# Two 64-row halves in place of a gather for four gate tiles, and a new order around the gates

## The chip, the cores and the metric

The kernel runs on the 8 cores of one Trainium2 chip. Each core computes 128 of the 1024 frames and gets a window of up to 1024 frames that ends with its own. The metric is the device time of the slowest core in microseconds (us); the time before is the median of three runs. The profile is one execution, shown for its slowest core.

## What is computed

One layer of a hybrid streaming block. Cut to the part around the change:

```python
h = rms_norm(x, norm_pre_mix)
lru_u, lru_y, q, k, v, g_lru_pre, g_attn_pre = split(h @ w_in)     # 1280, 1280, 1024, 256, 256, 1024, 1024
u = causal_depthwise_conv(lru_u, conv_w) + conv_b                  # 4 taps
ub = u.reshape(B, S, 16, 80)                                       # 16 blocks of 80 channels
r = sigmoid(einsum("bsnc,ncd->bsnd", ub, w_rg) + b_rg)
i = sigmoid(einsum("bsnc,ncd->bsnd", ub, w_ig) + b_ig)
log_a = -8 * r * softplus(-lru_lambda); a = exp(log_a)
b = sqrt(-expm1(2 * log_a)) * (i * u)
lru_h = scan(h_t = a_t * h_(t-1) + b_t)
merged = sigmoid(g_lru_pre + ..) * ((lru_h * gelu(lru_y)) @ w_lru_br) \
       + sigmoid(g_attn_pre + ..) * (window_attention(q, k, v) @ w_attn_br)
x = x + rms_norm(merged @ w_out)
x = x + rms_norm(swiglu(rms_norm(x)))                              # d_ff 2816
```

## The kernel before

The 1280 channels of the recurrent branch are ten tiles of 128 (KR = 10), each over 1024 frames. The blocks of 80 channels do not line up with the tiles, so tile j of the gates needs its own channels and some of its neighbours. In four tiles (MIXED = 1, 3, 6, 8, here the straddling tiles) these are the first 64 channels of tile j+1 and the last 64 of tile j-1. In the other six (NEAR) they are 32 channels.

Matmul operands are float32 split into a high part (written by ScalarE) and a low part (written by VectorE); a product is three matmuls: high by high, high by low, low by high. Weights come in **units** of 512 KB (a gate unit 256 KB). SyncE loads them in the order of the list `UNITS` into three raw slots; a load waits until the unit three places earlier has its low part. `hi_upto` (ScalarE, line 788) and `lo_upto` (VectorE, line 1052) write the two parts into five split slots; ScalarE waits until TensorE is done with the unit five places earlier. Units of gl1, ga0 and ga1 are multiplied unsplit in float32 (line 507) and cost ScalarE and VectorE nothing.

The loop runs over the tiles, s = 0 to 9. In step s TensorE projects tile s (`in_proj`, line 461, 48 matmuls into banks 0 and 1), multiplies two units of the core's own frames (`own_unit`, 12 matmuls of lines 495 to 497; q0, q1, y0, y1 in turn), and then the gates of tile s-2 (`gates`, line 490: 24 matmuls for a straddling tile, 16 for another). VectorE takes the projection out of PSUM (`input_out`, line 1114), makes three taps of the convolution (line 1121, after ScalarE's first tap, line 814) and the low part of the result (line 1126), and then serves tile s-2: `gated_input` (line 1130), `amplitude` (lines 1136 and 1139) and `recur` (the scan, line 1147, and the copy of the core's own frames, which sets `h_kept`). ScalarE makes the high part of the convolution (`conv_hi`, line 822), `rate` (line 829), `decay` (836), `input_gate` (841), `decay_half` (846), and the square root `gate_root` (851) with a table load before it and another after it. `own_out` (line 856) takes a finished own block out of PSUM. Where unit splits stand between these is set by the lists `LO_AT` and `HI_AT`, four places a step: `HI_AT[s][2]` stands between `decay_half` and `gate_root`, and holds the gate unit of tile s-1.

GpSimd's `mix(j)` copies the neighbour channels of tile j, by DMA from `uc_hl` (the split convolution, three tiles deep) to `mix_hl`: two transfers of 512 KB for a straddling tile (lines 399, 400), three or six small ones for the others (line 405). It waits until the gates of tile j-1 are done, because there is one `mix_hl`. `gates(j)` waits for it.

After the loop the order is written out by hand: TensorE runs y2 0 and 1, `turn_queries`, gl0 0 and 1, the gates of tile 8, gl0 2 and 3, the gates of tile 9, and then the scores of the four attention groups (64-row matmuls) with units of gl1, ga0 and ga1 between them. VectorE makes softmax (`softmax_in`, `softmax_out`), the recurrences of tiles 8 and 9 and the branch gates (`gate_out`, line 1156), up to the last `gate_out(3)`, and goes on to the low part of the first lru unit. The lru, attention and output projections follow, then the feed-forward part, whose loads wait for the last lru unit.

Of the kernel before, what the change touches and what calls it, by code (L numbers as in the profile page):

```python
# [20 lines left out]
P = 128  # L21
# [36 lines left out]
def mix_dmas(j):  # L58
    return 2 if j in MIXED else 3 * len(NEAR[j])


def mix_count(j):

    return 16 * sum(mix_dmas(i) for i in range(j + 1))
# [20 lines left out]
U = {unit: n for n, unit in enumerate(UNITS)}  # L85
N_UNITS = len(UNITS)
# [14 lines left out]
LO_AT[KR - 1] = [U["y2", 0] + 1, U["y2", 1] + 1, U["gl0", 0] + 1, U["gl0", 1] + 1]  # L101
HI_AT = {s: LO_AT[s][1:] + [LO_AT[s + 1][0]] for s in range(KR - 1)}
HI_AT[KR - 1] = LO_AT[KR - 1][1:] + [U["gate", KR - 2] + 1]

BANK_OF = {"q0": 6, "q1": 7, "y0": 6, "y1": 7, "y2": 6, "gl0": 7, "gl1": 6, "ga0": 7, "ga1": 6}
DVE_OUT = ["k", "gl0", "gl1", "ga0", "ga1"]
# [5 lines left out]
N_B_RAW, N_B_SPLIT = U["gl0", 1], U["ga0", 2]  # L112
# [4 lines left out]
def ring(n, own, first, more, ffn_first, ffn):  # L117
# [4 lines left out]
    if n < ffn_first:  # L122
# [12 lines left out]
            ring(RING[n], RAW, RING[N_B_RAW], [None, RAW, None, None, RAW + 1, RAW + 2], RING[N_FFN], F_RAW)  # L135
# [26 lines left out]
def build(nc, x_d, x_own_d, par_d, rows_d, alibi_d, eye_d, w_d, wg_d, out_d):  # L162
    with ExitStack() as ctx:
# [124 lines left out]
        def width(n):  # L288
# [8 lines left out]
            sem("g_post_loaded"))  # L297
        zeroed, prep_act, prep_dve = sem("zeroed"), sem("prep_act"), sem("prep_dve")
# [32 lines left out]
        def done(*unit):  # L331

            return U[unit] + 1

        def block_done(name):
            return max(n for (what, _), n in U.items() if what == name) + 1
# [15 lines left out]
        def _(sync):  # L352
            def weights(n):
                name, i = UNITS[n]
                last = before(n, RAW_SLOT)
                if last in FULL:
                    sync.wait_ge(unit_done, last + 1)
                elif last is not None:
                    sync.wait_ge(w_lo_made, SPLITS[last + 1])
                elif n >= N_FFN:  # L360
                    sync.wait_ge(unit_done, done("lru", KR - 1))
                    if n - N_FFN >= F_RAW - 2:
                        sync.wait_ge(w_lo_made, SPLITS[N_FFN])
                        sync.wait_ge(unit_done, max(FULL) + 1)
                elif n in ONCE:
                    sync.wait_ge(*((unit_done, LAST_OWN_SPLIT + 1) if ONCE[n] < ONCE_X else (h_kept, KR)))
                elif RAW_SLOT[n] == RAW:
                    sync.wait_ge(taps, 3 * KR)
                elif RAW_SLOT[n] > RAW:
                    sync.wait_ge(unit_done, done("gate", KR - 3))  # L370
                    sync.wait_ge(mix_made, mix_count(KR - 2))
# [19 lines left out]
        def _(pool):  # L391
            def mix(j):

                pool.wait_ge(uc_lo_made, min(j + 2, KR))
                if j:
                    pool.wait_ge(unit_done, done("gate", j - 1))
                if j in MIXED:
                    half = P // 2
                    pool.dma_start(rd(mix_hl[0:half]), rd(uc_hl[0:half, (j + 1) % 3])).then_inc(mix_made, 16)
                    pool.dma_start(rd(mix_hl[half:P]), rd(uc_hl[half:P, (j - 1) % 3])).then_inc(mix_made, 16)  # L400
                    return
# [11 lines left out]
            for j in range(KR - 2):  # L413
# [14 lines left out]
        def _(pe):  # L428
# [37 lines left out]
            def gates(j):  # L466
# [3 lines left out]
                pe.wait_ge(uc_lo_made, j + 1)  # L470
                pe.wait_ge(mix_made, mix_count(j))
                if j in NEAR:
                    pe.wait_ge(w_stacked, sorted(NEAR).index(j) + 1)
                own_hi, own_lo = uc_hl[:, j % 3, 0, :], uc_hl[:, j % 3, 1, :]
                for g, free in enumerate((r_made, i_made)):
# [7 lines left out]
                    if j in MIXED:  # L483
                        steps += [(w_h[:, near], mix_hl[:, 0, :]), (w_h[:, near], mix_hl[:, 1, :]),
                                  (w_l[:, near], mix_hl[:, 0, :])]
                    else:
                        steps += [(w_h[0:STACKED, near], mix_hl[0:STACKED, 0, :])]
                    for i, (w, x) in enumerate(steps):
                        for b in range(HB):
                            last = mm(ps[:, 2 + 2 * g + b, :], w, x[:, b * 512:(b + 1) * 512],  # L490
                                      start=(i == 0), stop=(i == len(steps) - 1))
                    last.then_inc(unit_done if g else r_mm, 1)
# [191 lines left out]
            for s in range(2, KR):  # L684
                in_proj((s,))
                for name, i in OWN_UNITS[2 * s:2 * s + 2]:
# [3 lines left out]
                gates(s - 2)  # L690
# [8 lines left out]
            gates(KR - 2)  # L699
            for i in range(2, 4):  # L700
                own_unit("gl0", i)
            gates(KR - 1)

            scores(0)
            pe.wait_ge(act_out, 5)
            for i in range(2):
                own_unit("gl1", i)
            scores(1)
            for i in range(2, 4):
                own_unit("gl1", i)  # L710
            scores(2)
            pe.wait_ge(dve_out, 2)
            for i in range(2):
                own_unit("ga0", i)
            scores(3)
            turn_probs(0)
            for i in range(2, 4):
                own_unit("ga0", i)
            pe.wait_ge(dve_out, 3)
            for i in range(2):  # L720
# [3 lines left out]
            for i in range(2, 4):  # L724
                own_unit("ga1", i)
# [43 lines left out]
        def _(act):  # L769
# [3 lines left out]
            def hi_upto(end):  # L773

                for n in range(split[0], end):
# [4 lines left out]
                    if last is not None:  # L780
                        act.wait_ge(unit_done, last + 1)
# [694 lines left out]
```

## Time and profile before

| | |
|---|---|
| median of 3 runs | 435.82 us (435.63 to 436.1) |
| the profiled execution's own time | 436.37 us |
| its span, slowest core (spans 429.6 to 434.4) | 434.4 us |
| TensorE busy (matmul) | 399.1 us, 92% |
| VectorE busy | 355.3 us, 82% |
| ScalarE busy | 306.2 us, 70% |
| GpSimd busy | 19.5 us, 4% |
| HBM read | 84.54 MB, 196 GB/s over the span |

A busy share is an average over the whole span, and stages have different limits. A matmul's time includes its way through the array, so two that follow each other overlap; the distance between starts is what one costs. The same holds, less, on ScalarE and VectorE.

### The profile page before, as it was taken

The numbers are of one execution on the slowest core, as the hardware profiler recorded it, in microseconds if no ns is written. First come the engines' busy times: TensorE is split into PE (matmuls) and PEld (weight loads), VectorE is DVE, ScalarE is ACT, GpSimd is POOL, SyncE is SP. The second block draws the span as 40 slices with busy tenths as digits, with TensorE's granted clock in tenths as the row PEclk, the third lists the DMA queues.
The fourth block names the chain that finished last, engine by engine and source line by source line (L and its number), as shares of the span: only waits on it lengthen the run. The fifth ranks groups of instructions, "written<-read, shape, count | busy, mean of one in ns | idle before, by whom it ended". The sixth has DMA issues, their size and how long they took to land.

```text
span 434.4 us, 4867 instructions; the slowest of 8 cores (429.6 to 434.4 us)
## 1 busy us (share of the span) xinstructions
PE 399.1 (92%) x1744; PEld 313.4 (72%) x1744; DVE 355.3 (82%) x397; ACT 306.2 (70%) x387; POOL 19.5 (4%) x43
## 2 busy tenths in 40 slices
PE   7899999999999999897594999999969999999994
PEld 6688987888888888686473655678757888887772
DVE  1797998789898988989845489998988989987883
ACT  3994448786868778696854785775778777677673
POOL 1000010020001100020200000000000000000000
PEclk9898999999999999999867999999986999999998
DMA  7854244753636245564995269959999999999961
GB/s 180 282 178 145 75 131 137 181 139 92 156 111 181 84 122 141 150 183 163 226 338 180 73 177 274 336 212 263 327 325 340 316 322 340 335 332 315 328 226 48
DMA packets 27464, 91.94 MB, mean 212 GB/s; under 512 B 3296, under 2 KB 5344, under 8 KB 26800
## 3 DMA queue, kind: packets, MB, share of 16 engines
q1 hardware_dynamic: 24976, 80.81, 59.5%
q0 software_dynamic: 2464, 10.82, 9.3%
q8 instruction: 14, 0.23, 0.2%
q14 instruction: 10, 0.08, 0.1%
HBM read 84.54 MB, written 0.52 MB: 196 GB/s over the span
## 4 chain that ended last, share of the span: by engine, by line
PE 33%; DVE 26%; DMA 17%; ACT 16%; issue 7%; SPq 0%; DVEq 0%; ACTq 0%
DMA f_raw<-w_units 12%; DVE uc L1121 8%; PE ps L461 6%; PE ps L495 6%; PE ps L497 5%; PE ps L496 5%; PE ps L507 5%; DVE g_i L1147 4%; PE ps L490 3%; DMA w_raw<-w_units 3%; ACT uc L814 3%; DVE u_raw L1114 2%; ACT L851 2%; DVE g_i L1136 2%; ACT g_r L846 2%
## 5 line engine op out<-in xcount | busy, mean ns | idle before, releaser
L1052 DVE TENSOR_TENSOR x_lo<-f_raw,x_hi 128x1024 fp32r<-128x1024 f32 x66 | 78.6, 1222 | 10.6 <-ACT x_hi L788 10.2
L788 ACT ACTIVATE x_hi<-f_raw 128x1024 fp32r<-128x1024 f32 x66 | 67.4, 1055 | 12.9 <-DMA f_raw<-w_units 12.9
L788 ACT ACTIVATE w_hi<-w_raw 128x1024 fp32r<-128x1024 f32 (+1 forms) x50 | 48.7, 982 | 27.6 <-DMA w_raw<-w_units 20.2
L1052 DVE TENSOR_TENSOR w_lo<-w_raw,w_hi 128x1024 fp32r<-128x1024 f32 (+1 forms) x50 | 56.6, 1134 | 12.7 <-ACT w_hi L788 12.7
L461 PE MATMUL ps<-x_hi,w_hi 128*128 128x512 f32 x160 | 50.9, 399 | 4.0 <-DVE x_lo L1062 4.0
L461 PE MATMUL ps<-x_lo,w_hi 128*128 128x512 f32 x160 | 50.8, 399 | 0.0
L461 PE MATMUL ps<-x_hi,w_lo 128*128 128x512 f32 x160 | 50.7, 399 | 0.0
L1121 DVE SCALAR_TENSOR_TENSOR uc<-u_raw,par,uc 128x1024 f32<-128x1024 f32 x30 | 38.6, 1285 | 2.8 <-ACT uc L814 2.1
L461 PEld LDWEIGHTS ps<-x_hi,w_hi 128*128 128x128 f32 x160 | 30.5, 192 | 11.1 <-issue 4.2
L495 PE MATMUL ps<-x_hi,h_hi 128*128 128x512 f32 x88 | 36.9, 420 | 0.9 <-DVE h_lo L1343 0.9
L490 PE MATMUL ps<-uc_hl,w_hi 128*128 128x512 f32 x80 | 25.0, 439 | 13.7 <-issue 6.9
L496 PE MATMUL ps<-x_hi,h_lo 128*128 128x512 f32 x88 | 35.8, 407 | 0.0
L497 PE MATMUL ps<-x_lo,h_hi 128*128 128x512 f32 x88 | 35.8, 406 | 0.0
L461 PEld LDWEIGHTS ps<-x_hi,w_lo 128*128 128x128 f32 x160 | 30.8, 192 | 6.8
L461 PEld LDWEIGHTS ps<-x_lo,w_hi 128*128 128x128 f32 x160 | 30.8, 192 | 6.8
L495 PE MATMUL ps<-w_hi,x_hi 128*128 128x512 f32 (+1 forms) x78 | 28.8, 369 | 2.3 <-DVE w_lo L1052 2.3
L490 PEld LDWEIGHTS ps<-uc_hl,w_hi 128*128 128x128 f32 x80 | 16.6, 213 | 19.2 <-issue 9.5
L497 PE MATMUL ps<-w_lo,x_hi 128*128 128x512 f32 (+1 forms) x78 | 28.3, 363 | 0.0
L496 PE MATMUL ps<-w_hi,x_lo 128*128 128x512 f32 (+1 forms) x78 | 28.2, 362 | 0.0
L822 ACT ACTIVATE uc_hl<-uc 128x1024 fp32r<-128x1024 f32 x10 | 10.6, 1060 | 19.7 <-DVE uc L1121 19.7
L1136 DVE SCALAR_TENSOR_TENSOR g_i<-g_e,g_i 128x1024 f32<-128x1024 f32 x10 | 12.2, 1225 | 14.8 <-ACT g_i L851 14.8
L1147 DVE TENSOR_TENSOR_SCAN g_i<-g_e,uc 128x1024 f32<-128x1024 f32 x10 | 22.9, 2292 | 0.3
(224 smaller groups left out, 821.2 us busy)
## 6 DMA issues: line engine op xcount, KB each, us to landing
f_raw<-w_units SPq DMA_DIRECT2D x67, 512.0 KB, 13.5
w_raw<-w_units SPq DMA_DIRECT2D x51, 512.0 KB, 5.2
b_raw<-w_units SPq DMA_DIRECT2D x15, 512.0 KB, 8.1
x_raw<-x_t SPq DMA_DIRECT2D x8, 512.0 KB, 9.2
mix_hl<-uc_hl POOLq DMA_DIRECT2D x8, 512.0 KB, 7.6
w_raw<-w_gates SPq DMA_DIRECT2D x8, 256.0 KB, 2.6
xl_f<-w_units SPq DMA_DIRECT2D x4, 512.0 KB, 10.1
mix_hl<-uc_hl POOLq DMA_DIRECT2D x12, 128.0 KB, 4.4
```

Of the source, the lines that this page charges most:

```text
L461: last = mm(ps[:, bank + b, :], w[:, c], x[:, k, b * 512:(b + 1) * 512], start=(k == 0 and i == 0), stop=(k == KD - 1 and i == 2))
L490: last = mm(ps[:, 2 + 2 * g + b, :], w, x[:, b * 512:(b + 1) * 512], start=(i == 0), stop=(i == len(steps) - 1))
L495: mm(out, x_h, w_h, start=first, stop=False)
L496: mm(out, x_l, w_h, start=False, stop=False)
L497: return mm(out, x_h, w_l, start=False, stop=last)
L507: last = mm(ps[:, BANK_OF[name], 0:wide], x_tok[:, k, :], raw_of(n)[:, c], start=(k == 0), stop=(k == KD - 1))
L788: fn(shaped(hi_of(n)[:, c], n), raw_of(n), ACT.Copy).then_inc(w_hi_made, 1)
L814: fn(uc[:, s % 3, :], u_raw[:, 0:W], ACT.Identity, bias=col("conv_b", s), scale=col("conv_w", s))\
L1052: tt(shaped(lo_of(n)[:, c], n), raw_of(n), shaped(rd(hi_of(n)[:, c]), n), ALU.subtract).then_inc(w_lo_made, 1)
L1121: stt(uc[:, s % 3, :], u_raw[:, k:k + W], col("conv_w", k * KR + s), uc[:, s % 3, :], ALU.mult, ALU.add)\
L1136: stt(g_i[:], g_e[:], 1.0, g_i[:], ALU.add, ALU.mult).then_inc(amp_made, 1)
L1147: nc.vector.tensor_tensor_scan(g_i[:], g_e[:], uc[:, j % 3, :], 0.0, ALU.mult, ALU.add).then_inc(scanned, 1)
```

## The change

`mix` handles only the NEAR tiles and waits for the tiles that it reads and for the NEAR tile before. A straddling tile reads `uc_hl` directly: its 128 neighbour rows are two operands of 64 rows, one on each half of the array's rows; in the first turn the halves write different banks, and in the second they swap. `conv_hi` then waits for those gates. In the loop the gates stand right behind the projection (from step 3 on), their unit ahead of the two own units, and `own_out` moves behind `decay_half`. After the loop gl1 and ga0 (unsplit) take the place of y2 and gl0 around the gates of tiles 8 and 9; y2 and gl0 go between the scores. `TURN` is TensorE's order and `DONE` a unit's count in it.

```diff
 for _s in range(2, KR):
-    UNITS += [("u", _s)] + OWN_UNITS[2 * _s:2 * _s + 2] + [("gate", _s - 2)]
-UNITS += [("y2", 0), ("y2", 1), ("gl0", 0), ("gl0", 1), ("gate", KR - 2), ("gl0", 2), ("gl0", 3), ("gate", KR - 1)]
-for _name in ("gl1", "ga0", "ga1"):
-    UNITS += [(_name, i) for i in range(4)]
+    UNITS += [("u", _s)] + OWN_UNITS[2 * _s:2 * _s + 2]
+    UNITS.insert(len(UNITS) - (2 if _s > 2 else 0), ("gate", _s - 2))
+UNITS += [("gate", KR - 2), ("gate", KR - 1)]
+for _name, _n in (("gl1", 4), ("ga0", 4), ("y2", 2), ("gl0", 4), ("ga1", 4)):
+    UNITS += [(_name, i) for i in range(_n)]
...
-LO_AT[KR - 1] = [U["y2", 0] + 1, U["y2", 1] + 1, U["gl0", 0] + 1, U["gl0", 1] + 1]
+LO_AT[KR - 1] = [U["gate", KR - 2] + 1] + 3 * [U["gate", KR - 1] + 1]
...
-                pool.wait_ge(uc_lo_made, min(j + 2, KR))
+                pool.wait_ge(uc_lo_made, max(tile for tile, _, _ in NEAR[j]) + 1)
                 if j:
-                    pool.wait_ge(unit_done, done("gate", j - 1))
-                if j in MIXED:
-                    half = P // 2
-                    pool.dma_start(rd(mix_hl[0:half]), rd(uc_hl[0:half, (j + 1) % 3])).then_inc(mix_made, 16)
-                    pool.dma_start(rd(mix_hl[half:P]), rd(uc_hl[half:P, (j - 1) % 3])).then_inc(mix_made, 16)
-                    return
+                    pool.wait_ge(unit_done, done("gate", max(i for i in NEAR if i < j)))
...
-            mix(KR - 2)
+            mix(KR - 1)
+            pool.wait_ge(unit_done, done("gate", KR - 2))
             pool.dma_start(x_f[:, 4:4 + KV, 0:GRP * KEYS], alibi_d).then_inc(alibi_loaded, 16)
             pool.wait_ge(u_out, KR)
+            pool.wait_ge(scored, 1)
             pool.dma_start(x_own[:], x_own_d).then_inc(x_own_loaded, 16)
-            mix(KR - 1)
...
+            def straddle(j, w_h, w_l):
+                near = ((slice(0, P // 2), (j + 1) % 3), (slice(P // 2, P), (j - 1) % 3))
+                for turn in range(2):
+                    for g in range(2):
+                        if turn:
+                            pe.wait_ge(half_near, 4 * MIXED.index(j) + 2 * g + 2)
+                        for i, (w, part) in enumerate(((w_h, 0), (w_h, 1), (w_l, 0))):
+                            for half, (r, tile) in enumerate(near):
+                                b = half ^ turn
+                                last = mm(ps[:, 2 + 2 * g + b, :], w[r, (2 * g + 1) * P:(2 * g + 2) * P],
+                                          uc_hl[r, tile, part, b * 512:(b + 1) * 512], start=False,
+                                          stop=(turn == 1 and i == 2))
...
                 in_proj((s,))
+                if s > 2:
+                    gates(s - 2)
                 for name, i in OWN_UNITS[2 * s:2 * s + 2]:
...
-                own_unit("y2", i)
+                own_unit("gl1", i)
+            gates(KR - 2)
+            for i in range(2, 4):
+                own_unit("gl1", i)
             turn_queries()
             pe.wait_ge(act_out, 4)
             for i in range(2):
+                own_unit("ga0", i)
+            gates(KR - 1)
+            for i in range(2, 4):
+                own_unit("ga0", i)
+            scores(0)
+            pe.wait_ge(dve_out, 2)
+            for i in range(2):
+                own_unit("y2", i)
+            scores(1)
+            pe.wait_ge(dve_out, 3)
+            for i in range(2):
                 own_unit("gl0", i)
...
                 if s >= 3:
-                    act.wait_ge(mix_made, mix_count(s - 2))
-                    act.wait_ge(unit_done, done("gate", s - 3))
+                    if s - 2 in MIXED:
+                        act.wait_ge(unit_done, done("gate", s - 2))
...
-            hi_upto(U["gl0", 2] + 1)
+            rate(KR - 2)
+            decay(KR - 2)
+            input_gate(KR - 2)
+            decay_half(KR - 2)
             act.wait_ge(q_turned, 1)
             fn(q_hi[:], banks(0).rearrange("p (c q) -> p c q", c=4), ACT.Copy).then_inc(q_hi_made, 1)
...
-            lo_upto(U["gl0", 2] + 1)
+            gate_out(0)
+            gated_input(KR - 2)
             dve.wait_ge(q_hi_made, 1)
             tt(q_lo[:], banks(0).rearrange("p (c q) -> p c q", c=4), rd(q_hi[:]), ALU.subtract).then_inc(q_lo_made, 1)
-            lo_upto(U["gate", KR - 1] + 1)
-            gated_input(KR - 2)
             amplitude(KR - 2)
             recur(KR - 2)
-            lo_upto(U["gl1", 1] + 1)
-            gate_out(0)
+            lo_upto(U["y2", 1] + 1)
+            gate_out(1)
+            gated_input(KR - 1)
             softmax_in(0)
-            gated_input(KR - 1)
-            lo_upto(U["gl1", 3] + 1)
+            lo_upto(U["gl0", 1] + 1)
             softmax_in(1)
+            lo_upto(U["gl0", 3] + 1)
             softmax_out(0)
-            softmax_in(2)
             amplitude(KR - 1)
             recur(KR - 1)
-
-            gate_out(1)
+            softmax_in(2)
```

ScalarE's list after the first lines above goes on: `gate_root(8)`, `rate(9)`, the splits of y2, `decay(9)`, `input_gate(9)`, `decay_half(9)`, gl0 0 and 1, `exps(0)`, gl0 2 and 3, `gate_root(9)`, `own_out` of y2.

## Rows read from the trace of the kernel before

**Rows 1.** Chain that ended last, in order of time: start us, us, what

```profile
75.28 9.34 DMA w_raw<-w_units
...
178.91 1.14 DVE u_raw L1114
...
197.82 1.14 DVE u_raw L1114
...
217.14 0.61 DVE w_lo L1052
```

**Rows 2.** Timeline of ScalarE, step 5 and step 9: start us, us, instruction, idle before

```profile
125.49 0.68 ACT L856 ACTIVATE q_f<-ps,rstd_t 128x512 f32<-128x512 f32 x1
126.06 1.11 ACT L829 ACTIVATE g_r<-ps,half_b 128x1024 f32<-128x1024 f32 x1
128.64 1.06 ACT L822 ACTIVATE uc_hl<-uc 128x1024 fp32r<-128x1024 f32 x1 [1.47 <-DVE uc L1121]
129.60 1.23 ACT L836 ACTIVATE g_e<-g_r,sp 128x1024 f32<-128x1024 f32 x1
...
132.87 0.61 ACT L788 ACTIVATE w_hi<-w_raw 128x512 fp32r<-128x512 f32 x1
133.50 1.28 ACT L851 ACT_TABLE_LOAD   x1
...
208.46 1.04 ACT L788 ACTIVATE w_hi<-w_raw 128x1024 fp32r<-128x1024 f32 x1
209.52 1.28 ACT L851 ACT_TABLE_LOAD   x1
```

**Rows 3.** Timeline of VectorE after the loop

```profile
236.48 0.74 DVE L1156 SCALAR_TENSOR_TENSOR x_f<-ps,rstd_t,x_f 128x512 f32<-128x512 f32 x1
243.45 0.96 DVE L1194 SCALAR_TENSOR_TENSOR xl_f<-ps,x_f 128x768 f32<-128x768 f32 x1 [6.23 <-PE ps L497]
...
248.68 0.96 DVE L1194 SCALAR_TENSOR_TENSOR xl_f<-ps,x_f 128x768 f32<-128x768 f32 x1 [1.68 <-PE ps L497]
...
253.91 0.96 DVE L1194 SCALAR_TENSOR_TENSOR xl_f<-ps,x_f 128x768 f32<-128x768 f32 x1 [1.55 <-PE ps L497]
...
272.95 1.21 DVE L1052 TENSOR_TENSOR b_lo<-xl_f,b_hi 128x1024 fp32r<-128x1024 f32 x1
```

**Rows 4.** Timeline of TensorE: gates of tile 3 to next projection; gates of tiles 8, 9

```profile
122.27 1.09 PE L490 MATMUL ps<-uc_hl,w_hi 128*128 128x512 f32 x4
...
127.87 0.63 PE L461 MATMUL ps<-x_hi,w_hi 128*128 128x512 f32 x2
...
217.97 2.04 PE L490 MATMUL ps<-uc_hl,w_hi 128*128 128x512 f32 x4 [5.49 <-DVE w_lo L1052]
...
226.30 0.39 PE L495 MATMUL ps<-w_hi,x_hi 128*128 128x512 f32 x1
...
235.28 2.04 PE L490 MATMUL ps<-uc_hl,w_hi 128*128 128x512 f32 x4 [6.01 <-issue]
```

**Rows 5.** Timeline of GpSimd: the gathers for tiles 7 and 9

```profile
187.94 2.87 POOL L405 DMA_DIRECT2D mix_hl<-uc_hl  x6 [17.88 <-DVE uc_hl L1126]
...
227.06 1.48 POOL L405 DMA_DIRECT2D mix_hl<-uc_hl  x3 [17.83 <-PE ps L490]
```

**Rows 6.** Stretches: length; PE, PEld, DVE, ACT, POOL busy; clock; DMA share; GB/s

```profile
217.00:226.00 9.00, 8.03 (x23) 6.39 (x24) 4.14 (x5) 3.56 (x4) 0.00 (x0) 0.62 1.03 350
...
262.00:275.00 13.00, 13.00 (x53) 7.43 (x52) 12.69 (x24) 6.34 (x16) 0.00 (x0) 1.00 0.98 284
```

**Rows 7.** Chain in order of time, scores: a 64-row matmul of 256 columns; two unsplit units

```profile
242.12 0.12 PE ps L496
...
243.41 3.63 PE ps L507 x8
```

**Rows 8.** DMA issues: KB each, median us from issue to landing

```profile
w_raw<-w_units SPq DMA_DIRECT2D x51, 512.0 KB, 5.2
...
mix_hl<-uc_hl POOLq DMA_DIRECT2D x12, 128.0 KB, 4.4
```

More of the change, by code:

```diff
@@ L55 @@
 STACKED = 3 * STACK
-def mix_dmas(j):
-    return 2 if j in MIXED else 3 * len(NEAR[j])
 def mix_count(j):
-    return 16 * sum(mix_dmas(i) for i in range(j + 1))
+    return 16 * sum(3 * len(NEAR[i]) for i in NEAR if i <= j)
 OWN_UNITS = [("k", 0), ("k", 1), ("v", 0), ("v", 1)] + [
@@ L85 @@
 U = {unit: n for n, unit in enumerate(UNITS)}
+TURN = [unit for unit in UNITS if unit not in (("gate", KR - 2), ("gate", KR - 1))]
+TURN.insert(TURN.index(("gl1", 1)) + 1, ("gate", KR - 2))
+TURN.insert(TURN.index(("ga0", 1)) + 1, ("gate", KR - 1))
+DONE = [TURN.index(unit) + 1 for unit in UNITS]
 N_UNITS = len(UNITS)
@@ L100 @@
 LO_AT[1] = [U["q0", 0] + 1] + 2 * [U["q0", 1] + 1] + [U["gate", 0] + 1]
-LO_AT[KR - 1] = [U["y2", 0] + 1, U["y2", 1] + 1, U["gl0", 0] + 1, U["gl0", 1] + 1]
+LO_AT[KR - 1] = [U["gate", KR - 2] + 1] + 3 * [U["gate", KR - 1] + 1]
 HI_AT = {s: LO_AT[s][1:] + [LO_AT[s + 1][0]] for s in range(KR - 1)}
-HI_AT[KR - 1] = LO_AT[KR - 1][1:] + [U["gate", KR - 2] + 1]
-BANK_OF = {"q0": 6, "q1": 7, "y0": 6, "y1": 7, "y2": 6, "gl0": 7, "gl1": 6, "ga0": 7, "ga1": 6}
-DVE_OUT = ["k", "gl0", "gl1", "ga0", "ga1"]
+HI_AT[KR - 1] = 4 * [U["gate", KR - 1] + 1]
+BANK_OF = {"q0": 6, "q1": 7, "y0": 6, "y1": 7, "gl1": 6, "ga0": 7, "y2": 6, "gl0": 7, "ga1": 6}
+DVE_OUT = ["k", "gl1", "ga0", "gl0", "ga1"]
 RAW, SPLIT = 3, 5
@@ L111 @@
 F_RAW_ORDER = [0, 1, 4, 5, 6, 7, 8, 9, 10, 2, 3]
-N_B_RAW, N_B_SPLIT = U["gl0", 1], U["ga0", 2]
+N_B_RAW, N_B_SPLIT = U["ga0", 0], U["ga1", 0]
 XS, SQ = 5, 4
@@ L331, in done @@
         def done(*unit):
-            return U[unit] + 1
+            return DONE[U[unit]]
         def block_done(name):
-            return max(n for (what, _), n in U.items() if what == name) + 1
+            return max(DONE[n] for (what, _), n in U.items() if what == name)
         def banks(b, n=2):
@@ L411, in _ @@
             pool.dma_start(eye[:], eye_d).then_inc(eye_loaded, 16)
-            for j in range(KR - 2):
+            for j in sorted(NEAR)[:-1]:
                 mix(j)
@@ L697, in _ @@
             for i in range(2):
+                own_unit("ga0", i)
[9 more added lines that the diff above has]
+            for i in range(2):
                 own_unit("gl0", i)
-            gates(KR - 2)
+            scores(2)
             for i in range(2, 4):
                 own_unit("gl0", i)
-            gates(KR - 1)
-            scores(0)
+            scores(3)
             pe.wait_ge(act_out, 5)
             for i in range(2):
[L707 to L715, printed above, removed]
+                own_unit("ga1", i)
             turn_probs(0)
             for i in range(2, 4):
-                own_unit("ga0", i)
-            pe.wait_ge(dve_out, 3)
-            for i in range(2):
                 own_unit("ga1", i)
@@ L962, in _ @@
                 step(s)
-            hi_upto(U["gl0", 2] + 1)
+            rate(KR - 2)
+            decay(KR - 2)
+            input_gate(KR - 2)
+            decay_half(KR - 2)
             act.wait_ge(q_turned, 1)
             fn(q_hi[:], banks(0).rearrange("p (c q) -> p c q", c=4), ACT.Copy).then_inc(q_hi_made, 1)
-            own_out("y2", y_f[:, 1024:D_RNN])
-            hi_upto(U["gl0", 3] + 1)
-            rate(KR - 2)
-            decay(KR - 2)
-            hi_upto(U["gate", KR - 1] + 1)
-            input_gate(KR - 2)
-            decay_half(KR - 2)
             gate_root(KR - 2)
@@ L980, in _ @@
             decay_half(KR - 1)
+            hi_upto(U["gl0", 1] + 1)
             exps(0)
+            hi_upto(U["gl0", 3] + 1)
             gate_root(KR - 1)
+            own_out("y2", y_f[:, 1024:D_RNN])
             act.wait_ge(act_out, 5)
```

56 lines of the change are left out of this document (33 added, 23 removed).

## The prediction

> **What bounds the kernel now.** I read the chain of waits in order of time first. From step 3 to step 9 of the loop it never touches TensorE: it goes from VectorE to ScalarE and back, and step 8 begins at 178.91, step 9 at 197.82, so a step takes 18.91 us; the last recurrence of the loop ends at 217.14 [rows 1]. ScalarE's timeline shows why: the high part of the convolution, the three functions of the gates, one unit split, the table load and the root follow each other without a gap, and VectorE waits for the root [rows 2]. TensorE's timeline is full in the loop and empty behind it: 5.49 us before the gates of tile 8, for a unit's low part, and 6.01 us before those of tile 9 [rows 4], which wait for a gather that GpSimd could not issue before 227.06, when the gates of tile 8 were done [rows 5]. After each of the two holes TensorE runs at a lower granted clock (0.62 as a mean, between the levels 1.2 and 2.4 GHz) [rows 6]. VectorE, waiting for scores behind these gates, idles 6.23, 1.68 and 1.55 us [rows 3]; then it is full (12.69 of 13.00 us [rows 6]) up to its last branch gate, which ends at 272.95 [rows 3]. I measure the change at that instant: what follows (lru, attention, output, and the last part, whose loads wait for the last lru unit) is the same work in the same order and moves with it.
>
> **The loop: +4.7 us.** Two pieces of ScalarE enter the bare stretch. (1) The split between `decay_half` and `gate_root` was the gate unit, half as wide, and becomes the second own unit. The half one takes 0.63 (132.87 to 133.50), a full one in the same place 1.06 (208.46 to 209.52) [rows 2]: 0.43 more, in steps 2 to 8, together 3.0. (2) `own_out` takes 0.57 (125.49 to 126.06) in a place where ScalarE still idles 1.47 us behind it [rows 2]; it cost nothing there. Behind `decay_half` it costs 0.57 in steps 3, 5 and 7: 1.7. VectorE's own list does not lengthen: the same splits in another order. In step 9 the split leaves (1.06) and `own_out` comes (0.57): -0.5. So step 9 begins at 197.82 + 4.7 = 202.5, and the loop's last recurrence ends at 217.14 + 4.7 - 0.5 = 221.35.
>
> **Behind the loop: given back, and more.** The gates of tile 8 no longer need a gather, and the one for tile 9 waits only for the gates of tile 7. So ScalarE can start at once: three functions 3.27 (129.60 to 132.87), the copy of the queries 0.96 (as the one at 128.64, same shape), then table, root and VectorE up to the end of a recurrence, 7.62 (209.52 to 217.14) [rows 1, 2]. Sum 11.85: the recurrence of tile 8 ends at 233.2 (before: 236.48 [rows 3]).
>
> VectorE then has its list. Before it took 236.48 to 272.95, 36.47, with 9.46 idle: 27.0 of work. One `gate_out` (0.74) is done earlier, six splits (y2 and gl0) are added at 1.21 each, 7.26 [rows 3]: 33.5. In its full stretch VectorE left 0.31 of 13.00 empty [rows 6], over 33.5 that is 0.8. 233.2 + 33.5 + 0.8 = 267.5, against 272.95: **-5.45 us**.
>
> This holds if VectorE never waits for TensorE there. TensorE's pitch is 5.60/24 = 0.233 a matmul (122.27 to 127.87) [rows 4]. Projection 9 can start when its unit is split in step 8: 183.2 + 1.14 + 1.21 = 185.6, and ends after 48 matmuls at 196.8. The gates of tile 7 now stand right behind it, and their gather comes late: 187.94 + 4.3 (the loss up to step 8) + 2.87 to issue + 4.4 to land = 199.5 [rows 5, 8]; TensorE idles 2.7. Sixteen matmuls and two own units: 206.0. The first unit of gl1 (3.63/2 = 1.82 [rows 7]) ends at 207.8; the second has the slot of the gate unit of tile 8, which VectorE frees at about 204.3; landing 5.2 [rows 8] gives 209.5, another 1.7 idle. From 211.3: gates of tile 8 (5.6), gl1 (3.6), query turns (about 1.0) to 221.5, and ScalarE asks for them at 224.6. Then ga0, the gates of tile 9, ga0, the scores of the first group (12 at 0.12 [rows 7]) to 233.9, and VectorE asks at 233.2 + 2.4 + 0.7 + 1.2 = 237.5. TensorE has 2.4 to 3.6 us to spare at every handover (least at the rate of tile 9). That is the cover: a stretch at the low clock, which made the gates of tile 8 take 8.33 instead of 5.60 [rows 4], is just hidden; beyond it each us counts.
>
> **The queues.** GpSimd: four pairs of 512 KB gathers go. In the chain one load took 9.34 beside such a pair [rows 1] and 5.2 is usual [rows 8], so the relief is 0 to 4.1 us; I take 0, as other steps show no load on the chain, and keep 4.1 for the low end. The mask (1536 KB) now waits for the gates of tile 8, until 217; asked for at 237.5, it shares 20 us with seven units, 5.1 MB in all, 18 us at the 284 GB/s of [rows 6]. `x_own` waits for the first scores and is used far later. SyncE: loads of gl1 to ga1 wait for TensorE's units one by one; the only one that TensorE meets is the second of gl1, above. The new wait of `conv_hi` for the gates of a straddling tile holds back `decay` and everything behind it; in the forecast they end before the taps do, so 0.
>
> **The two halves.** Before, 12 matmuls of 128 rows served the neighbours of a straddling tile; now 24 of 64 rows do. No row shows two halves of the array in use together. Bounds: 12 pitches, 2.8 us, nothing added; or 24 pitches, 5.6, that is 2.8 more in each of four tiles. The only 64-row matmuls, those of the scores, cost 0.12 for 256 columns [rows 7], the column rate of a full one, so they leave half the array idle. I take the low bound: the two halves read different rows and write different banks, and no row gives a thing that they would share. The high bound makes the first rival below.
>
> The Trainium skill (TensorEngine Tiling (Array Packing), Key Properties) says that different tiles of the array load and multiply in parallel, by which the sum would be 430.4 and not 433.6; no run so far shows it. The same section speaks against the change where it says that a change of tiling mode drains TensorE: two drains in each of the four tiles, which no row prices.
>
> **Sum.** The profiled execution has a span of 434.4 and a time of 436.37; the median of the runs is 0.55 lower, 435.82. Taking 5.45 off gives 430.9 for that execution and **430.4 us** for the median.
>
> **Rivals.** *The halves go one after another* (433.6). The loop's three tiles and the tail pay 2.8 each on TensorE. A step with a straddling tile would then take TensorE 11.2 + 8.4 + 2.8 = 22.4 us, the others still 17.7, against 19.3 to 19.9 of the chain. So TensorE regains its lead between straddling tiles; only the first, in step 3, meets no lead yet and costs its 2.8, and in the tail 2.8 meets a cover of 2.4, so 0.4. For it: no row shows overlap. If nothing were hidden, 11.2, or 441.6.
>
> *The second own unit comes late, and the loop pays more than the tail gives* (slower, 443.3). Its place is the new split in front of the root. SyncE sends its 512 KB when the next projection's unit is split, 2.35 after a step's start, and ScalarE now asks for it at 10.64 (208.46 - 197.82 [rows 1, 2]), or 11.2 in odd steps: 8.3 or 8.9 us. Before, the load in that place was half as big. Two loads that share the engines would take 2 x 5.2 = 10.4: 2.1 in four steps and 1.5 in three, 12.9. It decides from a landing of 9.3 in every step (4 x 1.0 + 3 x 0.4 = 5.5); from there it is slower than before. For it: the 9.34 of [rows 1]. Against: the usual 5.2, and that one stood beside a gather which is gone. Landings a little shorter end within no change.
>
> **Chances.** Forecast 0.61, halves in turn 0.16, late unit 0.23, of which 0.08 near the point of balance. So faster 0.77, same 0.08, slower 0.15; 0.2% (0.9 us) is about what a measurement of this kernel can tell. The range runs from 430.4 - 4.1 = 426.3 to 436.8, which takes in the first rival and the late unit a little past its balance, not its full price.
>
> **What would show it.** Right: steps of 19.3 and 19.9 us, step 9 at 202.5, recurrence of tile 8 ending at 233, the last branch gate at 267.5, no idle VectorE between these two, 24 neighbour matmuls in 2.8 us. Wrong: a straddling tile's gates over 7 us on TensorE; ScalarE waiting for a DMA between `decay_half` and the root; VectorE waiting for scores; a step still of 18.9 us would mean that the two pieces stay hidden, and the time would be near 426.

## The result and the profile after

The changed kernel takes **431.11 us** (median of four runs, 429.55 to 432.89) against 435.76 for the kernel before beside it: ratio 0.9893, 95% interval 0.9854 to 0.9932. The forecast was 430.4. The profiled execution took 429.55 with a span of 427.8 on its slowest core, core 2. The chips of the experiments ran many executions, of the kernel before too, at a lower granted clock on some or all cores, so an experiment is compared with kernels of the same chip only: by the ratio, or by the median span of those cores whose mean granted clock was at least 0.957, which no core reached on the second chip.

The chain that ended last in the profile of the change, in order of time (start us, us, what):

```profile
64.99 1.24 DVE u_raw L1141
...
162.85 1.14 DVE u_raw L1141
...
182.75 1.14 DVE u_raw L1141
...
202.08 1.14 DVE u_raw L1141
```

A step now takes 19.90 us (162.85 to 182.75) or 19.33 (182.75 to 202.08) where it took 18.91 [rows 1], and the chain still goes from VectorE to ScalarE and back. ScalarE's timeline of steps 8 and 9 shows the two pieces that entered:

```profile
192.26 1.23 ACT L873 ACTIVATE g_r<-g_r,sp 128x1024 f32<-128x1024 f32 x1
193.40 1.04 ACT L812 ACTIVATE w_hi<-w_raw 128x1024 fp32r<-128x1024 f32 x1
194.46 1.28 ACT L878 ACT_TABLE_LOAD   x1
...
212.72 0.67 ACT L883 ACTIVATE y_f<-ps,rstd_t 128x512 f32<-128x512 f32 x1
213.40 1.28 ACT L878 ACT_TABLE_LOAD   x1
```

The split in front of the table load is a full unit (193.40 to 194.46) where half a unit stood [rows 2], and nothing waits in front of it. In step 9 the own block's output stands there alone.

VectorE, at the end of the loop and behind it:

```profile
209.58 1.23 DVE L1153 TENSOR_TENSOR uc_hl<-uc,uc_hl 128x1024 fp32r<-128x1024 f32 x1 [0.20 <-ACT uc_hl L849]
...
220.94 0.74 DVE L1183 SCALAR_TENSOR_TENSOR x_f<-ps,rstd_t,x_f 128x512 f32<-128x512 f32 x1
...
232.81 0.23 DVE L1176 COPY h_own<-g_i 128x128 f32<-128x128 f32 x1
232.95 2.35 DVE L1079 TENSOR_TENSOR w_lo<-w_raw,w_hi 128x1024 fp32r<-128x1024 f32 x2
...
265.19 0.73 DVE L1183 SCALAR_TENSOR_TENSOR x_f<-ps,rstd_t,x_f 128x512 f32<-128x512 f32 x1
265.85 1.21 DVE L1079 TENSOR_TENSOR b_lo<-xl_f,b_hi 128x1024 fp32r<-128x1024 f32 x1
```

The loop's last recurrence ends at 220.94, that of tile 8 at 232.95, the last branch gate at 265.85, against 236.48 and 272.95 for the last two before [rows 3]. The three waits for scores (6.23, 1.68 and 1.55 us in [rows 3]) are gone: from 232.95 to 265.85 no row of VectorE shows an idle time.

TensorE (L508 are the 64-row matmuls of the neighbours): neighbours of tile 1, then the gates of tiles 7 to 9 and what stands between them:

```profile
84.69 0.63 PE L490 MATMUL ps<-uc_hl,w_lo 128*128 128x512 f32 x2
85.25 0.74 PE L508 MATMUL ps<-uc_hl,w_hi 64*128 64x512 f32 x4
85.82 0.40 PE L508 MATMUL ps<-uc_hl,w_lo 64*128 64x512 f32 x2
...
87.93 0.39 PE L508 MATMUL ps<-uc_hl,w_lo 64*128 64x512 f32 x2
88.25 0.50 PE L517 MATMUL ps<-w_hi,x_hi 128*128 128x512 f32 x1
...
197.39 1.18 PE L490 MATMUL ps<-uc_hl,w_hi 128*128 128x512 f32 x4 [1.04 <-issue]
...
207.23 1.98 PE L529 MATMUL ps<-w_raw,x_tok 128*128 128x512 f32 x4 [1.34 <-DMA w_raw<-w_units]
210.90 1.18 PE L490 MATMUL ps<-uc_hl,w_hi 128*128 128x512 f32 x4 [1.69 <-issue]
...
216.87 3.70 PE L529 MATMUL ps<-w_raw,x_tok 128*128 128x512 f32 x8
...
224.32 1.49 PE L490 MATMUL ps<-uc_hl,w_hi 128*128 128x512 f32 x4
```

24 neighbour matmuls of 64 rows take 85.25 to 88.25, 3.0 us, and so they do in all four straddling tiles on all eight cores. The holes of 5.49 and 6.01 us [rows 4] became 1.69 us and none. Stretches of the same trace (columns as in [rows 6]) show that the clock no longer falls there, that it falls behind the last branch gate instead, and that VectorE is full:

```profile
203.00:217.00 14.00, 10.97 (x51) 6.52 (x50) 9.14 (x10) 10.71 (x10) 0.42 (x1) 1.00 0.63 207
217.00:226.00 9.00, 9.00 (x30) 4.90 (x31) 6.37 (x8) 6.13 (x8) 0.81 (x1) 1.00 0.80 261
...
253.00:266.00 13.00, 9.86 (x50) 6.04 (x48) 12.59 (x27) 10.13 (x29) 0.00 (x0) 1.00 1.03 300
...
266.50:273.30 6.80, 6.80 (x20) 3.99 (x18) 6.71 (x11) 3.13 (x6) 0.00 (x0) 0.50 0.73 246
```

The mean clock of 217 to 226 was 0.62 [rows 6] and is now 1.00, the level of 2.4 GHz, so the gates of tile 8 take 5.97 us (210.90 to 216.87) and not 8.33. Behind the last branch gate, where the profile before has no such stretch ahead of 322.8, the clock is 0.50 for 6.8 us, the level of 1.2 GHz; the other cores have one of 3.4 to 10.2 us there. By the DMA view of the change unit loads land in 4.7 us (median) and not 5.2, a gather of 128 KB in 2.7 and not 4.4 [rows 8].

### The profile page after: what moved, and what is told of

The parts are those of the page before. It is cut to its first block, busy times and chain, and to the rows that moved or that the text cites. A ratio compares the mean times of both kernels' runs of the same rounds, so it can differ in the third digit from the quotient of the medians.

```text
span 427.8 us, 4946 instructions; the slowest of 8 cores (424.1 to 427.8 us)
## 1 busy us (share of the span) xinstructions
PE 398.1 (93%) x1792; PEld 309.1 (72%) x1792; DVE 354.9 (83%) x397; ACT 305.3 (71%) x387; POOL 15.4 (4%) x35
## 4 chain that ended last, share of the span: by engine, by line
PE 33%; DVE 30%; ACT 17%; DMA 11%; issue 7%; SPq 0%; DVEq 0%; ACTq 0%
DMA f_raw<-w_units 9%; PE ps L462 9%; PE ps L517 8%; PE ps L519 7%; PE ps L518 7%; DVE uc L1148 7%; DVE g_i L1174 5%; DVE g_i L1163 3%; DVE uc L1166 3%; ACT L878 3%; ACT g_r L873 3%; ACT g_e L863 3%; ACT uc L838 2%; ACT g_i L878 2%; DVE u_raw L1141 2%
## 5 line engine op out<-in xcount | busy, mean ns | idle before, releaser
L1079 DVE TENSOR_TENSOR w_lo<-w_raw,w_hi 128x1024 fp32r<-128x1024 f32 (+1 forms) x52 | 57.6, 1116 | 15.8 <-ACT w_hi L812 15.8
L517 PE MATMUL ps<-x_hi,h_hi 128*128 128x512 f32 x88 | 36.5, 415 | 0.9 <-DVE h_lo L1369 0.9
L518 PE MATMUL ps<-x_hi,h_lo 128*128 128x512 f32 x88 | 35.3, 401 | 0.0
L519 PE MATMUL ps<-x_lo,h_hi 128*128 128x512 f32 x88 | 35.3, 401 | 0.0
L838 ACT ACTIVATE uc<-u_raw,par 128x1024 f32<-128x1024 f32 x10 | 12.5, 1248 | 24.6 <-DVE u_raw L1141 24.6
L490 PE MATMUL ps<-uc_hl,w_hi 128*128 128x512 f32 x80 | 22.6, 404 | 3.2 <-issue 3.2
```

The lines of the kernel that those rows point to most:

```text
L517: mm(out, x_h, w_h, start=first, stop=False)
L518: mm(out, x_l, w_h, start=False, stop=False)
L519: return mm(out, x_h, w_l, start=False, stop=last)
L838: fn(uc[:, s % 3, :], u_raw[:, 0:W], ACT.Identity, bias=col("conv_b", s), scale=col("conv_w", s))\
L1079: tt(shaped(lo_of(n)[:, c], n), raw_of(n), shaped(rd(hi_of(n)[:, c]), n), ALU.subtract).then_inc(w_lo_made, 1)
```

## The experiments

One table holds all of them. The pieces are medians over the eight cores of the profiled execution: the loop from the start of tile 1's `input_out` to that of tile 9 (the expectations call this start the first projection of the loop), from there to the end of the recurrence of tile 7, from it to that of tile 8, and on to the last branch gate. Spans are medians of the cores described above, on the first and the third chip. Where a kernel ran twice, the pieces are of the first run with the loop's order of before, and of the second with the halves alone.

| kernel | loop | tile 7 | tile 8 | last gate | sum | spans, chip 1 / 3 | ratio to before |
|---|---|---|---|---|---|---|---|
| before | 145.5 | 19.4 | 18.7 | 36.5 | 220.0 | 431.0 / 431.1 | 1 |
| the change | 149.2 | 19.0 | 12.0 | 32.9 | 213.3 | 425.4 / 426.6 | 0.9893, as above |
| `own_out` behind the root | 147.3 | 18.6 | 12.0 | 33.1 | 211.1 | 423.8 / - | |
| loop order of before | 145.8 | 18.6 | 12.0 | 32.9 | 209.5 | 422.6 / 422.3 | 0.9792 (0.9758 to 0.9826) |
| that, gates of tile 1 first | 146.6 | 18.6 | 12.0 | 33.1 | 210.1 | | 0.9801 (0.9767 to 0.9834) |
| halves in turn | 149.4 | 19.0 | 12.0 | 32.9 | 213.4 | 425.8 / - | 0.9953 (0.9889 to 1.0017) |
| one half only | 152.6 | 19.0 | 13.4 | 35.0 | 220.6 | | 1.0006 (0.9977 to 1.0034) |
| gathers back | 149.3 | 19.0 | 24.0 | 35.3 | 227.6 | | 1.0241 (1.0207 to 1.0275) |
| halves alone | 145.9 | 19.4 | 22.8 | 27.4 | 215.5 | - / 427.0 | 0.9883 (0.9854 to 0.9911) |
| loop order of before, gl0 unsplit | 145.8 | 18.6 | 12.0 | 29.3 | 206.3 | - / 418.3 | |

The change itself ran on two chips beside the others.

> The changed kernel unchanged, as the reference for the runs beside it. By the first run 431.1 us, ratio to before 0.989 with a wide interval; in the profile the loop's last recurrence ends near 221 and the last branch gate near 266 (before: 217.1 and 272.95).

> The changed kernel itself, as a measure beside the three others: first projection of the loop to last branch gate 213.3 us on most cores, ratio to the kernel before 0.989.

Its pieces came out alike three times (sums of 213.3, 213.2 and 213.0), so they are a steadier measure than the times.

**The two pieces of the loop.** First `own_out` alone was moved, behind the root and its table reload:

```diff
-                for at_s, name, dst in ((3, "q0", q_f[:, 0:512]), ...
-                        own_out(name, dst)
                 hi_upto(HI_AT[s][2])
                 if s >= 2:
                     gate_root(s - 2)
                     tanh_table()
+                for at_s, name, dst in ((3, "q0", q_f[:, 0:512]), ...
+                        own_out(name, dst)
```

> own_out moved behind the table load that follows the root, where ScalarE idles. Theory A (the chain through ScalarE and VectorE paces the loop, and own_out in front of the root costs 0.57 us each): four places, 2.3 us less than the changed kernel, about 428.8; odd steps fall from 19.9 to 19.3 us. Rival B (the loop is paced by TensorE or by loads, and the two pieces are hidden): no difference from the changed kernel.

Its chain, tiles 7 to 9, on core 3:

```profile
158.55 1.14 DVE u_raw L1141
177.87 1.14 DVE u_raw L1141
197.18 1.15 DVE u_raw L1141
```

Every step takes 19.32 now, so the 0.57 us of the odd steps was `own_out` and nothing else. The sum falls by 2.2; the spans show 1.6 of it. Then the loop's order of before was restored, with the halves and the new tail kept:

```diff
-    UNITS += [("u", _s)] + OWN_UNITS[2 * _s:2 * _s + 2]
-    UNITS.insert(len(UNITS) - (2 if _s > 2 else 0), ("gate", _s - 2))
+    UNITS += [("u", _s)] + OWN_UNITS[2 * _s:2 * _s + 2] + [("gate", _s - 2)]
...
                 in_proj((s,))
-                if s > 2:
-                    gates(s - 2)
...
-                if s == 2:
-                    gates(0)
+                gates(s - 2)
```

> The loop in the order of before (own units, then gates; own_out in its old place; the gate unit between decay_half and the root), with the two halves and the new order behind the loop. Theory A: steps of 18.9 us again, step 9 at about 197.9, the loss of 4.7 us goes, less up to 0.8 in step 3, where the rate waits for gates that end later: about 427. Rival B (gates behind the projection are what makes the gain possible, as they free the split tiles early): conv_hi waits for the gates of tiles 1, 3 and 6 in the loop, 1 us or more each, and the time is 431 or above.

> Halves and new tail with the loop's order of before, once more beside the change. Theory (the loop's order is a loss of 0.43 a step for the full split and 0.57 in three steps for the own block's output, and nothing in the tail needs it): first projection of the loop to last branch gate 209.5, 3.8 less than the change; ratio to before 0.979 to 0.981, to the change 0.991. Rival (the earlier difference was a disturbed chip): ratio to the change 1.00.

Chain of the first of the two, tiles 7 to 9, and ScalarE in step 3, core 5:

```profile
158.16 1.15 DVE u_raw L1137
177.07 1.14 DVE u_raw L1137
195.98 1.15 DVE u_raw L1137
```

```profile
87.94 1.12 ACT L852 ACTIVATE g_r<-ps,half_b 128x1024 f32<-128x1024 f32 x1 [2.37 <-PE ps L507]
```

The steps are back at 18.90, which is the other 0.43 us. The tail's pieces stay as in the change, so the tail needs nothing of the loop's new order. The second run agrees (sum 209.8; its span is 0.990 of the change's). Of steps 3 to 8 only step 3 is longer, 19.8: `rate` waits 2.37 us for gates that stand behind two own units while TensorE has no lead. One kernel put just these gates ahead:

```diff
                 in_proj((s,))
+                if s == 3:
+                    gates(1)
...
-                gates(s - 2)
+                if s != 3:
+                    gates(s - 2)
```

(with `TURN` alike, and `own_out` of step 3 behind the root's table).

> The loop of before with halves and new tail (as in the run with the loop's order undone), but in step 3 the gates stand ahead of the two own units on TensorE, and the output of the first own block stands behind the root's table in that step. Theory (step 3 loses 0.95 there only because rate waits 2.37 us for gates behind two own units, TensorE having no lead yet): step 3 goes from 19.85 to 18.9 to 19.0, all others stay 18.90; first projection of the loop to last branch gate 209.5 - 0.9 = 208.6; time 426.5 against 427.3 for that run. Rival (the split that waits for its slot takes the place of the wait for the gates, as the 1.60 us wait in step 3 of the change): step 3 stays 19.5 to 19.9, time equal.

The rival held: step 3 took 19.9 to 20.4. A unit split now waits in the place of `rate`, 3.43 us on core 4, until an own unit behind the gates frees its slot:

```profile
89.46 1.06 ACT L813 ACTIVATE w_hi<-w_raw 128x1024 fp32r<-128x1024 f32 x1 [3.43 <-PE ps L520]
```

**The halves by themselves.** The loops of the 24 matmuls were swapped, so that three of one half come before three of the other:

```diff
-                        for i, (w, part) in enumerate(((w_h, 0), (w_h, 1), (w_l, 0))):
-                            for half, (r, tile) in enumerate(near):
+                        for half, (r, tile) in enumerate(near):
+                            for i, (w, part) in enumerate(((w_h, 0), (w_h, 1), (w_l, 0))):
```

> The three products of one half are issued before the three of the other, so neighbours in the queue use the same 64 rows and can overlap only where the half changes. Theory A (the halves overlap in the changed kernel, and TensorE has cover): a straddling tile's neighbour matmuls take 4.7 to 5.6 us instead of 2.9 on TensorE, and the time rises by about 2, to 433, nearly all in step 3, where the rate then comes late. Rival B (halves never overlapped): nothing changes on TensorE. Rival C (no cover): four times 2.3, about 440.

TensorE, neighbours of tile 8, core 7:

```profile
211.33 0.74 PE L508 MATMUL ps<-uc_hl,w_hi 64*128 64x512 f32 x4
211.90 0.39 PE L508 MATMUL ps<-uc_hl,w_lo 64*128 64x512 f32 x2
212.13 0.63 PE L508 MATMUL ps<-uc_hl,w_hi 64*128 64x512 f32 x4
...
214.33 3.70 PE L529 MATMUL ps<-w_raw,x_tok 128*128 128x512 f32 x8
```

They still take 3.0 us, and the rows stand in pairs: four matmuls with the high part of the weights, then two with the low part (single starts: 211.33 and 211.34, 211.67 and 211.68, 211.90 and 211.91), though the program issues high, high, low of one half and then of the other. The pieces equal those of the change, and the ratio's interval (0.9889 to 1.0017) takes in the 0.9893. This run could not tell the theories apart, since the order cost nothing. The next one could, by putting both operands on the lower half and leaving out the upper 64 neighbour rows:

```diff
-                near = ((slice(0, P // 2), (j + 1) % 3), (slice(P // 2, P), (j - 1) % 3))
+                near = ((slice(0, P // 2), (j + 1) % 3), (slice(0, P // 2), (j - 1) % 3))
```

> Both 64-row operands of a straddling tile are put on the lower half of the array; the upper 64 neighbour rows are left out (the lower ones stand for them, so numbers differ, the count of matmuls does not). Theory: the 3.0 us of the 24 neighbour matmuls come from two halves that work at the same time; on one half they take 24 pitches, 5.6 us, 2.6 more. Step 3 has 0.33 us of ScalarE idle to lose behind a split that already waits for these matmuls (1.60 us), so it becomes 21.5 instead of 19.33; the other straddling steps stay 19.3 or 19.9; in the tail the 2.6 is just covered. First projection of the loop to last branch gate: 213.2 + 2.2 = 215.4; time near 433.3. Rival (a 64-row matmul of 512 columns costs half a pitch by itself, whatever half it is on): the 24 stay at 3.0 us, step 3 at 19.33, time 431.1.

TensorE in step 3, and ScalarE in steps 3 and 5, core 0:

```profile
83.08 1.20 PE L508 MATMUL ps<-uc_hl,w_hi 64*128 64x512 f32 x4
84.12 0.63 PE L508 MATMUL ps<-uc_hl,w_lo 64*128 64x512 f32 x2
...
88.89 0.50 PE L517 MATMUL ps<-w_hi,x_hi 128*128 128x512 f32 x1
```

```profile
89.05 1.06 ACT L812 ACTIVATE w_hi<-w_raw 128x1024 fp32r<-128x1024 f32 x1 [4.41 <-PE ps L508]
...
129.38 1.06 ACT L812 ACTIVATE w_hi<-w_raw 128x1024 fp32r<-128x1024 f32 x1 [3.15 <-PE ps L508]
```

5.8 us for the same 24 matmuls (83.08 to 88.89), in all four tiles on all eight cores: the 3.0 needs two different halves. Step 3 became 22.3 where nothing else delayed step 2 (it takes 19.90 in the change; the 19.33 of the expectation is an even step's), and step 5 too grew, from 19.9 to 21.0, which no theory had. The whole gain is gone at 1.0006.

**The gathers, without the halves.** The straddling tiles got their gathers back in the new orders; the gather of tile 8 is issued ahead of that of tile 9 and the mask:

```diff
-                if j in MIXED:
-                    pe.wait_ge(uc_lo_made, j + 2)
-                else:
-                    pe.wait_ge(uc_lo_made, j + 1)
-                    pe.wait_ge(mix_made, mix_count(j))
+                pe.wait_ge(uc_lo_made, j + 1)
+                pe.wait_ge(mix_made, mix_count(j))
...
+                        steps += [(w_h[:, near], mix_hl[:, 0, :]), (w_h[:, near], mix_hl[:, 1, :]),
+                                  (w_l[:, near], mix_hl[:, 0, :])]
```

> The change with the gathers kept for the straddling tiles (order of units, projection then gates, and tail are those of the change). Theory (the halves pay by taking the gather out of the way of the gates, in the tail above all): gates of tile 8 must wait for a gather that can be issued only when the gates of tile 7 are done, at about 201, 3 to issue and 5 to 9 to land, and they start near 214 to 219 in place of 210.9; the query copy and the recurrence of tile 8 follow 4 to 5 later, and gates 9 wait for a gather behind gates 8 as well; 434 to 437. In the loop the gates stand right behind the projection, so a gather that lands late is met by TensorE, which has slack: steps stay 19.3 and 19.9. Rival (the new tail order does it all, the gather is hidden by the units of gl1): gates of tile 8 start within 1 us of 210.9, time 431.1.

TensorE and GpSimd, core 6:

```profile
206.21 3.60 PE L517 MATMUL ps<-w_raw,x_tok 128*128 128x512 f32 x8
222.60 2.04 PE L500 MATMUL ps<-uc_hl,w_hi 128*128 128x512 f32 x4 [12.80 <-DMA mix_hl<-uc_hl]
```

```profile
209.85 0.53 POOL L408 DMA_DIRECT2D mix_hl<-uc_hl  x1 [8.92 <-PE ps L517]
210.38 0.52 POOL L409 DMA_DIRECT2D mix_hl<-uc_hl  x1
```

Neither theory had the size. By the program the gather waits for the gates of tile 7, done at 203.40, and for VectorE's low part of tile 9, done at 209.55; it is issued 0.30 us behind the latter, on this core as on the seven others. (The row names TensorE, whose unsplit unit happens to end at 209.81.) The gates start 12.75 us after the issue, when the gather has landed among unit loads; TensorE stands for 12.80 us. The recurrence of tile 8 comes 24.0 us after that of tile 7, not 12.0. The loop's steps did stay at 19.3 and 19.9.

**The halves without the orders.** The kernel before got `straddle` in place of the four pairs of gathers, with the orders of TensorE, ScalarE and VectorE as before. What hung on those gathers changes with them: the gather of tile 9 waits for the gates of tile 7 and no longer for those of tile 8, and goes ahead of the mask and `x_own`; the load of the last gate unit waits for the gates of tile 8, which now read the channels themselves, and no longer for their gather:

```diff
-                    sync.wait_ge(unit_done, done("gate", KR - 3))
-                    sync.wait_ge(mix_made, mix_count(KR - 2))
+                    sync.wait_ge(unit_done, done("gate", KR - 2))
```

> The kernel before with the halves alone: no gathers for straddling tiles, orders of loop and tail as before. Theory (the tail's order carries more than half of the gain): step 2 up to 0.9 shorter without the gathers beside its loads, step 3 about 0.9 longer (rate waits for gates behind two own units), the other steps 18.90; gates of tile 8 still wait for their unit's low part near 217; gates of tile 9 no longer wait for a gather and start about 3 us earlier; last branch gate 2 to 3 earlier, time 433 to 434. Rival (the halves alone are the gain): last branch gate 5 or more earlier, time 431 or below.

> Halves without either order, once more beside the change. Theory (the tail's order is worth something by itself): 214.3 to 217 to the last branch gate against 209.5 with the new tail, 5 to 7 more, and 1 to 3 more than the change; ratio to before 0.988 to 0.992. Rival (the halves alone are worth all that the change gives): ratio equal to the change's within 0.1%.

TensorE and VectorE of the second, core 7:

```profile
215.18 2.08 PE L479 MATMUL ps<-uc_hl,w_hi 128*128 128x512 f32 x4 [5.32 <-DVE w_lo L1066]
...
228.33 1.18 PE L479 MATMUL ps<-uc_hl,w_hi 128*128 128x512 f32 x4 [1.64 <-DVE w_hi L1071]
```

```profile
227.06 0.69 DVE L1066 TENSOR_TENSOR w_lo<-b_raw,w_hi 128x512 fp32r<-128x512 f32 x1 [7.58 <-ACT w_hi L799]
```

The first hole stands as before (5.32 us, and the first four matmuls behind it take 2.08), and VectorE waits 7.58 us for a late gate unit, so tile 8 ends later than before (22.8 against 18.7). The second hole is gone, and with it VectorE's waits for the scores: 27.4 against 36.5. My theory of the first run missed by the size. In the second both held: the sum of 215.5 is in the range of the theory, and by the time (0.9883 against 0.9893, 427.0 against 426.6) the halves alone give about what the whole change gives, as the rival said.

**One step beyond.** VectorE's full list sets the last gate, so four splits were taken from it:

```diff
-FULL = {U[name, i] for name in ("gl1", "ga0", "ga1") for i in range(4)}
+FULL = {U[name, i] for name in ("gl1", "ga0", "gl0", "ga1") for i in range(4)}
```

> As the run with the loop's order of before, and the four units of gl0 multiplied unsplit in float32, as gl1, ga0 and ga1 are. Theory (VectorE's full list sets the last branch gate): four splits of 1.14 us leave it, so the 32.9 us from the recurrence of tile 8 to the last branch gate become 28.3, 209.5 becomes 204.9, ratio to before 0.969. Rival (a raw unit now stays in its slot until TensorE is done with it, and loads come too late; or VectorE waits for scores instead): 2 us or less of it is seen, ratio 0.975 or more.

VectorE, core 4:

```profile
226.70 0.23 DVE L1172 COPY h_own<-g_i 128x128 f32<-128x128 f32 x1
...
237.79 1.23 DVE L1159 SCALAR_TENSOR_TENSOR g_i<-g_e,g_i 128x1024 f32<-128x1024 f32 x1 [0.88 <-ACT g_i L874]
...
255.51 0.73 DVE L1179 SCALAR_TENSOR_TENSOR x_f<-ps,rstd_t,x_f 128x512 f32<-128x512 f32 x1
```

29.3 us in place of 32.9: 3.6 of the 4.6 is seen, and 0.88 of the rest is a wait for the root of tile 9. The span falls by 4.0 to 418.3. This version and the one with the loop's order of before beat both kernels.

## Why the prediction came out as it did

**The sign and the mechanism held; the share of the parts was not asked.** On the third chip the change splits into three: the halves take 4.1 us from the span (431.1 to 427.0), the new tail on top of them 4.7 (to 422.3), and the loop's new order gives 4.3 back (to 426.6). The forecast had the last as a loss of 4.7 and put the whole gain into the stretch behind the loop, which is where it lies. It did not say that the halves would give as much alone, nor that the new orders without them lose 2.4%. By the pieces up to the last branch gate the three are 4.5, 6.0 and 3.8. The prediction took what follows that gate as unchanged, and for the change it is (161.6 us before, 161.8 after, medians of the cores of the two profiles). The halves alone need 159.7 there, against 161.2 with the new tail (loop order of before, same chip), so the new tail returns 1.5 of its 6.0. The stretch at the low clock that stands behind the last gate with the new tail does not stand there with the halves alone; what it costs was not tested by itself.

**The loop, +4.7: the prices were exact, the sum was 1.0 too high.** 0.43 and 0.57 us are what the steps show (18.90, 19.33, 19.90), but the loop grew by 3.7 (145.5 to 149.2). The term that failed is step 2, where the sum has +0.43. Before, that step took 19.0 to 20.5 on the eight cores, 19.8 as a median; in the change it takes 19.33 on most, longer split included. ScalarE's second split of the step shows why: before it waited for a unit load (0.69 to 1.79 us over the cores), and in the change it waits 0.5 at most on seven of the eight. Before (with GpSimd's first 512 KB gather), then after:

```profile
68.42 1.06 ACT L788 ACTIVATE w_hi<-w_raw 128x1024 fp32r<-128x1024 f32 x1 [1.79 <-DMA w_raw<-w_units]
74.41 0.51 POOL L399 DMA_DIRECT2D mix_hl<-uc_hl  x1 [11.43 <-DVE uc_hl L1126]
```

```profile
67.52 1.06 ACT L812 ACTIVATE w_hi<-w_raw 128x1024 fp32r<-128x1024 f32 x1
```

That load is late before any 512 KB gather is issued, so the forecast's 0 for the relief on the queues (between 0 and 4.1) holds: with the gathers back in the new order step 2 still takes 19.34, and without them in the loop's order of before it stays 0.4 to 1.0 us above the 18.90 of the other steps (19.3 to 19.9, medians of the six runs). The loop's new order itself, with the half-wide gate unit ahead of that load, is the likely cause; no run tested it alone. Step 9 begins at 202.08 in place of 202.5.

**Behind the loop, 11.85 + 34.3: measured 12.0 + 32.9.** The chain of functions was right. VectorE's list was 1.4 too long: the 0.8 for unfilled time did not come, and a split between others costs its pitch, 1.14 (232.95 and 234.08 are the starts of two), not the 1.21 of a single row; six make 0.4, and 0.2 is not accounted for. So the last branch gate comes 6.7 us earlier over the eight cores, not 5.45, and 7.1 on the profiled ones.

**TensorE's cover held, by other waits than those named.** I had 2.7 us of idle before the gates of tile 7 and 1.7 before the second unit of gl1; they were 1.04 and 1.34. A third, of 1.69 before the gates of tile 8, was missing: a straddling tile reads the next tile's channels, so these gates wait until VectorE has the low part of tile 9 (209.58 to about 210.8) and start at 210.90. The forecast had 211.3 from a slot. The stretch at the low clock, for which the cover was meant, did not come there on the profiled core (two others show 3.4 us of it, 208.1 to 211.5); it came behind the last gate, where VectorE no longer waits for scores.

**The two halves: low bound right, rival mis-priced.** 12 pitches are 2.8 us, measured 3.0. Of the rest, 0.10 is the first pair, which takes 0.34 us to the next start (85.25 to 85.59), and 0.09 the gap behind the last pair: it begins at 87.93, a pitch later is 88.16, and the own unit begins at 88.25. A gap of the same size stands ahead of the 3.0 us: the last full matmul begins at 84.93, a pitch later is 85.16, and the halves begin at 85.25. The Trainium skill (TensorEngine Tiling (Array Packing), Key Properties) says that different tiles of the array work in parallel; the trace agrees, 3.0 us on two halves against 5.8 on one. The Trainium skill says in the same section that a change of tiling mode drains TensorE; the trace agrees, with those gaps of 0.09 us. The rival itself was priced at 3.2 us (433.6), but one half only stands at 1.0006 where the change stands at 0.9893, about 4.9 us of 435. The step that failed is that only the first straddling tile pays: step 5 still paid 1.1, as TensorE had not regained its lead, and the payment came through a split that waits for its slot, not through the gates. In the tail some cores lost nothing and others over 6 us, which no run explains.

**The late own unit, the slower rival, did not occur.** In steps 2 to 8 the split in front of the root starts without a wait for a load, on all eight cores. (Its balance is added up wrongly: 4 x 1.0 + 3 x 0.4 is 5.2 and not 5.5, so it lies at a landing of 9.34 us.)

**The time.** The profiled execution fell by 6.8 (436.37 to 429.55), as the pieces say; the median by 4.65, since the four runs spread to 432.89. The median landing 0.7 from the forecast is in part an accident: the gain in the trace was larger than forecast.

## What to carry to other kernels

A gather that sits between two engines costs its latency where no other work is ready, and its cost depends on the order around it: here the same orders were worth +2.4% with it and -1.1% without. Price each part of a bundled change alone and against the bare stretch (work without a gap) of the engine that holds the chain; 0.43 us put between `decay_half` and the root came back in every step. Where a list of one engine is full, the next gain is the cheapest item on it that another engine can take.

## What was not expected of the hardware

The matmuls of the two halves pair up in both orders that were tried. With three of one half ahead of three of the other, the trace still shows the second half's two high-part matmuls before the first half's third, and 3.0 us for 24. The Trainium skill (TensorE: Matmul & The Clock Gate, Packing small matmuls, The mechanism) says that matmuls start and end in program order; for the starts on two halves of the array's rows this trace differs, and the measurement decides here.

TensorE's granted clock stayed at the level of 2.4 GHz through idle times of 1.34 and 1.69 us (1.00 over 203 to 217). Behind those of 5.3 us (halves alone, 215.18 to 219.00) and 12.8 us (gathers back, 222.60 to 226.00) it was 0.50, the level of 1.2 GHz, and the first four matmuls took 2.08 and 2.04 us against 1.18. The length of one idle time does not settle it: in the change the clock was 0.50 over 266.5 to 273.3 too, behind idle times of 1.39 and 1.23 us only (before the matmuls at 259.26 and 266.07).
